# Bias on VectorE in the forward pass, carried decay on GpSimd in the backward pass, and another order of the expert products

### What is the reference?

```python
def reference(x, c, ...):
    h = rmsnorm(x, norm1_g) * (1.0 + scale1) + shift1
    proj = h @ w_in + b_in                       # u | v | z | x B C | dt
    zg, z, xbc, dt_raw = jnp.split(proj, IN_SPLITS, axis=-1)
    # gmlp: zg = gelu(zg); u, v = split(zg); v = layernorm(v); out = u * (w_s @ v + b_s)
    y_a = gmlp_mixer(zg, ...)
    # ssd: a forward and a backward scan over chunks of 128 tokens:
    #   carry = carry * decay + state;  y = (y_f + y_b + d * xs) * silu(z)
    y_b = ssd_mixer(z, xbc, dt_raw, ...)
    x = x + gate1 * (jnp.concatenate([y_a, y_b], -1) @ w_out)
    h = rmsnorm(x, norm2_g) * (1.0 + scale2) + shift2
    # 32 experts, two for each token: (silu(t @ w1[e]) * (t @ w3[e])) @ w2[e]
    return rmsnorm(x + gate2 * hier_moe(h, ...), final_g)
```

### What does the change do?

The bias of segments 0 and 2 is no longer a ninth matmul of each accumulation, but an addition of VectorE in PSUM (not for chunk 0); the bias is therefore held in all 128 partitions. The multiplication of the backward carry by its decay is done by GpSimd in place of VectorE. In the expert loop TensorE does the first product of tile n in one piece, and the short transposes of tile n in the same round; VectorE follows that order.

```diff
-    def dve_cdec(e, b):
-        ...
-        e.wait_ge(*a_cbk[b])
-        e.wait_ge(*v_car.last())
-        e.wait_ge(*a_dt[b // 4, "dc"])
-        e.tensor_tensor(out=carry[:], in0=carry[:], in1=bcl(dwb(b, 9), [128, 16, 64]), op=ALU.mult).then_inc(*v_car.up(b, "d"))
+    def pool_cdec(e, b):
+        ...
+        e.wait_ge(*a_cbk[b])
+        e.wait_ge(*v_car[b - 1])
+        e.wait_ge(*a_dt[b // 4, "dc"])
+        e.tensor_tensor(out=carry[:], in0=carry[:], in1=bcl(dwb(b, 9), [128, 16, 64]), op=ALU.mult).then_inc(*g_cd.up(b))
@@ dve_car
-            e.wait_ge(*v_car.last())
+            e.wait_ge(*g_cd[b])
@@ pool_backward, at the head of each chunk
+                pool_cdec(e, b)
@@ pool_weights
-        e.memset(bias3[:], 0.0).then_inc(*g_pro.up("bias3"))
-        e.dma_start(out=bias3[0:1].rearrange("p a b -> p (a b)"), in_=b_in[:, 0:3 * D]).then_inc(*d_fc.up("b"))
+        e.dma_start(out=bias3[:].rearrange("p a b -> p (a b)"), in_=b_in[0:1, 0:3 * D].partition_broadcast(128)).then_inc(*d_fc.up("b"))
@@ pe_fproj
+        product_alone = p > 0 and seg != 1
         for n in range(2):
             c0 = seg * 1024 + n * 512
             for kc in range(8):
-                e.matmul(bank(k + n), lhsT=hTc[p % 3][:, kc, :], rhs=wz[:, kc, c0:c0 + 512], start=(kc == 0), stop=False)
-            ins = e.matmul(bank(k + n), lhsT=e0[:], rhs=bias3[:, seg, n * 512:(n + 1) * 512], start=False, stop=True)
+                ins = e.matmul(bank(k + n), lhsT=hTc[p % 3][:, kc, :], rhs=wz[:, kc, c0:c0 + 512], start=(kc == 0), stop=(product_alone and kc == 7))
+            if not product_alone:
+                ins = e.matmul(bank(k + n), lhsT=e0[:], rhs=bias3[:, seg, n * 512:(n + 1) * 512], start=False, stop=True)
@@ act_gelu, segment 0 (act_z the same with segment 2)
-            e.wait_ge(*p_fpr[p, 0])
+            e.wait_ge(*(p_fpr[p, 0] if p == 0 else v_fb[p, 0]))
+    def dve_fbias(e, p, seg):
+        o_ = bank(where["fpr", p, seg], 2)
+        e.wait_ge(*p_fpr[p, seg])
+        e.tensor_tensor(out=o_, in0=o_, in1=bias3[:, seg, :], op=ALU.add).then_inc(*v_fb.up(p, seg))
@@ dve_forward
+            if 0 < p < NCH:
+                dve_fbias(e, p, 2)
             if 1 <= p <= NCH:
                 dve_h2(e, p - 1)
 ...
                 dve_yz(e, p)
                 dve_cb(e, p)
+                if p > 0:
+                    dve_fbias(e, p, 0)
                 dve_yb(e, p)
@@ pe_experts
             if n < NTL:
-                pe_exH(e, n, 0)
+                pe_exH(e, n)
             if n + 2 < NTL:
                 pe_exT(e, n + 2)
-            if 1 <= n <= NTL:
-                pe_exA(e, n - 1)
+            if n > 0:
+                pe_exY(e, n - 1)
             if n < NTL:
-                pe_exH(e, n, 1)
-            if 1 <= n <= NTL:
-                pe_exY(e, n - 1)
+                pe_exA(e, n)
@@ dve_experts
-            if 1 <= n <= NTL:
-                dve_exaT(e, n - 1)
             if n < NTL:
                 dve_exa(e, n)
-            if 1 <= n <= NTL:
+            if n > 0:
                 dve_exy(e, n - 1)
+            if n < NTL:
+                dve_exaT(e, n)
```

More of the change, by code:

```diff
@@ L153, in program @@
     v_pro, v_xn, v_hT, v_edge, v_dt = sig("v_pro"), sig("v_xn"), sig("v_hT"), sig("v_edge"), sig("v_dt")
+    v_fb = sig("v_fb")
     v_xs, v_ef, v_yo, v_y, v_xw, v_car, v_job = sig("v_xs"), sig("v_ef"), sig("v_yo"), sig("v_y"), sig("v_xw"), sig("v_car"), sig("v_job")
@@ L156, in program @@
     v_ex, v_cmb = sig("v_ex"), sig("v_cmb")
+    g_cd = sig("g_cd")
     g_pro, g_rx, g_ef, g_ln, g_ra = sig("g_pro"), sig("g_rx"), sig("g_ef"), sig("g_ln"), sig("g_ra")
@@ L963, in dve_ef_mul @@
         e.tensor_tensor(out=ef[:, hs, :], in0=ef[:, hs, :], in1=bcm(scT[:, g, :], [128, 8, 128]), op=ALU.mult).then_inc(*v_ef.up(b, "m", g))
-    def dve_cdec(e, b):
-        if b == 0 or b == NCH - 1:
-            return
-        e.wait_ge(*a_cbk[b])
-        e.wait_ge(*v_car.last())
-        e.wait_ge(*a_dt[b // 4, "dc"])
-        e.tensor_tensor(out=carry[:], in0=carry[:], in1=bcl(dwb(b, 9), [128, 16, 64]), op=ALU.mult).then_inc(*v_car.up(b, "d"))
     def dve_car(e, b):
@@ L1095, in dve_backward @@
                 nxt = b + 1 < NCH
-                dve_cdec(e, b)
                 if s < 3:
@@ L1145, in pool_rx @@
         pool_root(e, stt[:, 8 + c4:9 + c4], stt[:, c4:c4 + 1], D * EPS, 1, u, c4)
+    def pool_cdec(e, b):
+        if b == 0 or b == NCH - 1:
+            return
+        e.wait_ge(*a_cbk[b])
+        e.wait_ge(*v_car[b - 1])
+        e.wait_ge(*a_dt[b // 4, "dc"])
+        e.tensor_tensor(out=carry[:], in0=carry[:], in1=bcl(dwb(b, 9), [128, 16, 64]), op=ALU.mult).then_inc(*g_cd.up(b))
     def pool_keep(e, u):
@@ L1166, in pool_weights @@
         e.memset(e0[0:1, :], 1.0).then_inc(*g_pro.up("e0"))
-        e.wait_ge(*g_pro["bias3"])
-        e.dma_start(out=bias3[0:1].rearrange("p a b -> p (a b)"), in_=b_in[:, 0:3 * D]).then_inc(*d_fc.up("b"))
+        e.dma_start(out=bias3[:].rearrange("p a b -> p (a b)"), in_=b_in[0:1, 0:3 * D].partition_broadcast(128)).then_inc(*d_fc.up("b"))
         e.dma_start(out=lng_bc[:], in_=lngb[0:1, :].partition_broadcast(128)).then_inc(*d_fc.up("l"))
@@ L1596, in act_z @@
             e.wait_ge(*v_ss[p - 2, "z"])
-        e.wait_ge(*p_fpr[p, 2])
+        e.wait_ge(*(p_fpr[p, 2] if p == 0 else v_fb[p, 2]))
         e.activation(out=zs[p % 2][:], in_=bank(k, 2), func=AF.Silu).then_inc(*a_z.up(p))
@@ L2131, in pe_exT, with pe_exH @@
         ins.then_inc(*p_ex.up(i, "T"))
[L2133 to L2142, removed]
+    def pe_exH(e, i):
+        k, held = RH.take(("exH", i), v_ex[i, "a"])
+        for w in held:
+            e.wait_ge(*w)
+        e.wait_ge(*a_ex[i, "T"])
+        e.wait_ge(*d_wt[i % NSTR][i])
+        for kc in range(8):
             ins = e.matmul(bank(k), lhsT=hsT[i % 3][:, kc, :], rhs=wt[i % NSTR][:, kc * 512:(kc + 1) * 512], start=(kc == 0), stop=(kc == 7))
-        if part == 1:
-            ins.then_inc(*p_ex.up(i, "H"))
+        ins.then_inc(*p_ex.up(i, "H"))
     def pe_exA(e, i):
```

### What does the profiler show before the change?

How to read it: one execution, slowest core, us unless ns; L and a number is a source line. 1 busy time by engine, 2 the same in 40 slices (tenths; PEclk the granted TensorE clock), 3 DMA queues, 4 the chain that set the end, 5 groups by cost and what they waited for, 6 DMA issues and landing times.

```text
span 2204.7 us, 35024 instructions; the slowest of 8 cores (2172.1 to 2204.7 us)
## 1 busy us (share of the span) xinstructions
PE 1624.4 (74%) x10115; PEld 810.5 (37%) x10115; DVE 1368.4 (62%) x2017; ACT 1012.5 (46%) x1610; POOL 662.0 (30%) x949
## 2 busy tenths in 40 slices
PE   0887888789866589898989888898737887977000
PEld 0543444344433234344434444444313444433000
DVE  3256777777864467767667676767535544544777
ACT  3365565556544445555555554545422332332222
POOL 2010001101010122232333333332244554542886
PEclk9999999999988789999999999999958999999555
DMA  9648788877868965598989776763157786795687
GB/s 252 161 112 192 190 209 220 180 188 187 186 123 183 210 175 150 127 146 133 136 136 138 146 142 124 154 134 80 39 170 253 239 300 198 234 324 216 208 270 264
DMA packets 186409, 398.27 MB, mean 181 GB/s; under 512 B 75987, under 2 KB 88024, under 8 KB 180850
## 3 DMA queue, kind: packets, MB, share of 16 engines
q1 hardware_dynamic: 140082, 247.90, 40.4%
q0 software_dynamic: 45856, 147.36, 32.6%
q10 hardware_dynamic: 288, 0.79, 0.1%
HBM read 450.95 MB, written 165.85 MB: 280 GB/s over the span
## 4 chain that ended last, share of the span: by engine, by line
PE 47%; DMA 14%; issue 12%; DVE 10%; POOL 7%; ACT 5%; SPq 3%; another core or an unknown queue 1%; DVEq 1%; POOLq 0%; ACTq 0%
PE PS L1421 8%; PE PS L418 7%; DMA wt<-wc_s,IDXW 6%; PE PS L2143 5%; PE PS L473 4%; PE PS L1504 4%; POOL yg L2327 3%; PE PS L1491 3%; PE PS L2164 3%; PE PS L1500 2%; PE PS L522 2%; DMA B_s<-Bt 2%; SPq L1243 1%; PE PS L523 1%; DMA pre<-w_ada 1%
## 5 line engine op out<-in xcount | busy, mean ns | idle before, releaser
L1421 PE MATMUL PS<-wz,hTc 128*128 128x512 bf16 x1536 | 366.0, 381 | 0.0
L2143 PE MATMUL PS<-wt,hsT 128*128 128x512 bf16 x760 | 210.0, 402 | 31.9 <-DMA wt<-wc_s,IDXW 30.4
L2192 ACT ACTIVATE hsT<-PS 128x1024 bf16<-128x1024 bf16 x95 | 97.2, 1024 | 257.7 <-PE PS L2130 169.3
L1421 PEld LDWEIGHTS PS<-wz,hTc 128*128 128x128 bf16 x1536 | 148.6, 99 | 168.9 <-issue 4.5
L418 PE MATMUL PS<-hT,winx 128*128 128x512 bf16 x768 | 189.3, 396 | 16.8 <-ACT Ef L713 12.6
L1921 POOL TENSOR_SCALAR sm<-sm 128x1 f32<-128x1 f32 (+1 forms) x96 | 22.4, 233 | 426.5 <-ACT junk L1604 191.4
L2273 POOL DMA_INDIRECT wt<-wc_s,IDXW x95 | 94.8, 997 | 174.5 <-PE PS L2164 143.3
L522 PE MATMUL PS<-RR,gT 128*128 128x512 bf16 x256 | 103.1, 403 | 46.9 <-ACT scT L703 20.9
L1591 ACT ACTIVATE junk<-xr 128x1024 bf16<-128x1024 f32 x32 | 33.8, 1057 | 210.4 <-DVE xr L1713 210.4
L2235 DVE TENSOR_TENSOR yst<-PS,gate_bc 128x1024 bf16<-128x1024 f32 x95 | 116.2, 1223 | 18.7 <-PE PS L2164 16.5
L2164 PE MATMUL PS<-wt,aT 128*128 128x512 bf16 x380 | 100.8, 389 | 32.4 <-DVE aT L2226 28.6
(11 more groups left out here) (295 smaller groups left out, 3661.0 us busy)
## 6 DMA issues: line engine op xcount, KB each, us to landing
wc_s<-w13p POOLq DMA_DIRECT2D x64, 512.0 KB
ys_s<-yst SPq DMA_DIRECT2D x95, 256.0 KB
xin<-x SPq DMA_DIRECT2D x32, 512.0 KB, 6.8
xin<-w_ada SPq DMA_DIRECT2D x32, 512.0 KB, 5.8
wc_s<-w2p POOLq DMA_DIRECT2D x32, 512.0 KB
xr<-x SPq DMA_DIRECT2D x32, 512.0 KB
x_s<-xr SPq DMA_DIRECT2D x32, 512.0 KB
xc<-x_s SPq DMA_DIRECT2D x32, 512.0 KB, 13.7
```

The lines of the kernel that those rows point to most:

```text
L1421: e.matmul(bank(k + n), lhsT=hTc[p % 3][:, kc, :], rhs=wz[:, kc, c0:c0 + 512], start=(kc == 0), stop=False)
L2143: ins = e.matmul(bank(k), lhsT=hsT[i % 3][:, kc, :], rhs=wt[i % NSTR][:, kc * 512:(kc + 1) * 512], start=(kc == 0), stop=(kc == 7))
L2192: e.activation(out=flat(hsT[i % 3]), in_=bank(k).bitcast(BF16), func=AF.Copy).then_inc(*a_ex.up(i, "T"))
```

### How fast was the old version?

| what | before |
|---|---|
| median of 3 runs | 2234.25 us (2194.88 to 2341.56) |
| profiled execution, own time | 2206.22 us |
| its span on the slowest core | 2204.7 us |
| TensorE matmul busy | 1624.4 us (74%) |
| VectorE busy | 1368.4 us (62%) |
| ScalarE busy | 1012.5 us (46%) |
| GpSimd busy | 662.0 us (30%) |
| the same in 1700 to 1950 us (experts) | TensorE 213.69, VectorE 121.05, ScalarE 85.04, GpSimd 124.53 of 250 us |
| the same in 1270 to 1600 us (forward) | TensorE 282.87, VectorE 224.04, ScalarE 169.83, GpSimd 100.37 of 330 us |
| chain that ended last | PE 47%, DMA 14%, issue 12%, DVE 10%, POOL 7%, ACT 5% |

### What was expected?

The prediction took the expert stage to decide, with TensorE working almost without pause there. From about 2210 us, 80 for the experts and 15 for the forward pass gave 2305 us, range 2240 to 2370.

### Did it help?

The kernel now needs 6.8% more time.

The changed kernel took 2347.64 us (median of 10 runs, 2342.39 to 2376.89), the kernel before 2206.5 us in as many runs beside it. These medians of all runs are 141 us apart. The ratio is 1.0676, 95% interval 1.0622 to 1.073: slower, by about 149 us. The profiled execution took 2357.92 us, against 2206.22.

What follows compares the result with a forecast made beforehand.

Steps and rivals of the forecast that it cites:

- The expert stage, +80 us forecast: Expert loop: the new order puts 4.5 us per tile on the path, against a mean of 4.03; 80 us taken.
- 0.2 for the rest: Expert loop: estimate for the short transposes and semaphores of one tile, 0.2 us.
- two bounds: Expert stage, 95 tiles: 48 us more against the mean tile, 128 us more against an undisturbed tile.
- mean of 4.03: Expert stage before the change: 62 tiles of first-product matmuls in 250 us, 4.03 us for each tile.
- The forward pass, +15 us forecast: Forward pass: bias matmuls leave TensorE, two additions go to VectorE; net cost taken as 15 us.
- the credit: Forward pass: four bias matmuls of 0.21 us leave TensorE, 0.85 us for each of 31 chunks, or 26 us.
- the debit: Forward pass: VectorE gets two additions of about 1.22 us, 76 us in all, partly fitting into idle time.
- in others: Forward pass: in chunks other than the one shown, the norm waits behind VectorE's first addition; no separate size given.
- The backward pass, nothing forecast: Backward pass: about 1.2 us for each of 30 chunks moves from VectorE to GpSimd; TensorE bounds it, nothing taken.
- the upper bound of the expert term: Expert stage: 128 us more in 95 tiles, from +1.35 us against an undisturbed tile of 3.15 us.

### Why was the prediction right in direction and short in size?

The main cause is the order of the expert products. In the changed kernel TensorE has to run the short transposes of a tile in the same round as its first product, while ScalarE still copies the transposes of a later tile before it takes this tile's Silu. That left TensorE idle 1.20 us in a quiet tile and 130.5 us in all 95. The order alone, in the kernel before, took the expert stage (median of the eight cores) from 371.6 to 450.8 us and the kernel to 1.043 times its time. With ScalarE's Silu moved ahead of that copy, and nothing else changed, the median stage was back at 370.6 us. The whole kernel then stood at 1.0175 times before (1.0078 to 1.0272), since a pair of cores stayed behind; why is open.

*The expert stage, +80 us forecast: the mechanism was right, the closeness of the number in part luck.* The prediction said that TensorE would wait for transposes, copy, Silu and product in each tile. It priced the loop at 1.72 us for the first product, 2.59 for transposes, copy, Silu and product, and 0.2 for the rest, 4.5 us in all. It measured 4.73: 1.72, then 2.53 to the end of VectorE's product, and 0.48 for semaphores and the short transposes, more than twice the 0.2 allowed. Between its two bounds (48 us against a mean tile with its waits for weights, 128 against an undisturbed one) it took 80 without a working, because part of those waits and of the clock loss would be hidden by the new slack. They were: the wait for weights was 27.2 us before and is no longer among the waits of the first product, the clock went from 0.93 to 0.99, and the stage grew by 81.0 us. Per tile that is 4.81 us against 3.95 (452.6 and 371.6 us in 94 steps). The forecast's own 4.5 against its mean of 4.03 gives under 50 us; that the pick of 80 made up for the short transposes and for a mean that was taken from the slowest core is luck. The Trainium skill, in "PSUM — Partial Sum Buffer", section "Engine vs sequencer instructions", says that the queues of ScalarE, VectorE and GpSimdE are strictly first in, first out. By that rule a ready Silu must stand behind a copy that isn't ready, and the trace agrees: the Silu began at 1905.56, as the copy was ending, though its matmuls had ended about 1.5 us earlier.

*The forward pass, +15 us forecast: the step that failed.* The prediction credited TensorE with the 26 us of bias matmuls and set VectorE's additions off against idle time; +15 net means that the additions would cost some 41. The pass grew by 50.7 us, and with the bias change alone by 47.6. Two terms were wrong. First, the credit: with the matmuls kept beside the additions the pass was only 11.3 us longer, since only those of segment 2 (z) lie ahead of the norm. Second, the debit: with the matmuls kept, the additions cost 58.9 us (864.6 to 923.5). The 2.48 us that VectorE had idle ahead of the norm was no free slot, for the new addition has to wait for the end of the projection, which comes late in that gap, and the norm waits behind it. The prediction named this as happening "in others" and did not price it. With the addition of segment 2 alone, on core 5, the norm started 0.9 us later after the residual sum in about half of the chunks, about 1.1 later where router work lies between, and not later in 8 of 32; together 21.9 us, of the 27.4 that this addition cost the pass. The addition of segment 0 (u) alone cost 11.6: gelu's table load waited 0.92 us for it, and part of that was swallowed by a later wait of 0.77 us. The remaining 9 us came only with both, and their cause is open.

*The backward pass, nothing forecast: not settled.* The forward pass began at 709.9 us in the changed kernel and at 697.3 to 703.4 us in the seven kernels that have the old decay. The moved multiplication takes 1.89 us on GpSimd where VectorE took 1.22. So the median start is 6.5 to 12.6 us later. But the decay was not run alone, the cores of one run differ by 30 us in that start, and the slowest core began at 713.9 us against 713.8. That the moved decay costs anything is not shown.

*The sum.* 80 + 15 made 95 us, measured were about 149; the 36 us more in the forward pass and the 12.6 and 7.5 us at its two ends are most of the difference. The 7.5 us between the forward pass and the first expert store were not looked into; the other kernels have 77.0 to 85.2 us there. The time of 2347.64 lies within the range of 2240 to 2370 because the range left room for the upper bound of the expert term, not because the forward pass was understood.

### What carries over to other kernels?

When TensorE's order is changed, the orders of the engines that feed it have to be read with it: here one line's place on ScalarE was worth the whole 80 us of the median core. An idle gap of an in-order engine takes new work for free only if that work's input is there when the gap opens; price it by when it can end, not by how long it is. And a matmul that is taken away is worth something only where its end releases something.

### What did the runs show that was not expected?

Two additions of the same 1.22 us cost 27.4 us of the pass ahead of the norm and 11.6 ahead of gelu, though each delayed what follows it by about 0.9 us where it did: the delay of gelu ran into a wait that existed already.

Also unexpected was what happened to TensorE's clock. In the forward pass (1000 to 1500 us, core 5) the granted clock fell from 0.95 to 0.90 of the 2.4 GHz level. The first eight output matmuls of a chunk, which follow the waits, took 564 ns each on average with the forward bias alone, against 469 before. TensorE's busy time on core 5 rose from 745 to 758 us over the pass although the changed kernel has 124 matmuls fewer. The missing matmuls are not the reason: with the additions made and the matmuls kept, the clock was 0.91 and those matmuls took 554 ns.
